# Seven-product stage: low parts of the first pair, weight sums and bank-freeing sums in another place and order

## The diff under test

1. In the first pair the low parts of the weights of P5, P6, P4 and P7 (`w_low(3)` to `w_low(6)`) and P7's low part of x1 move from GpSimd to VectorE; VectorE takes all low parts in the order in which TensorE takes the products. GpSimd waits for all seven low weights before it goes on with the second pair.
2. The low part of P6 and of P4 is cut with its three blocks first and its last block second, that of P7 in two halves; TensorE waits at the block where each cut begins. ScalarE's high parts are put in the same order.
3. The weight sums of the first pair come ahead of `t_first` of the last block of x1, and ScalarE's first two weight splits ahead of scaling a block. The first two weight sums for the second pair come later: behind P7's low parts.
4. In the last pair VectorE takes the sum that frees a down-projection bank (`c11`) ahead of the others, and the input splits of the down projection are reordered to t = 0, 1 (both halves) ahead of t = 2.

```diff
 
         def u_at(q, t, half):
 
-            return 6 * q + (2 * t + half if q else 3 * half + t) + 1
+            return 6 * q + (2 * t + half if q else (0, 2, 1, 3, 4, 5)[2 * t + half]) + 1
 
         def sets_stored(q, s):
             return 16 * sum(k % 3 == s for k in range(8 * q + 8))
...
             o, half = {"P5": (0, 0), "P7": (0, 1), "P4": (1, 0), "P6": (1, 1)}[name]
             return x1[:].rearrange("p (k e) (h t) -> p e h k t", e=2, h=2)[:, o, half]
 
-        T_CUTS = {"P5": (slice(0, 2), slice(2, 4)), "P6": (slice(3, 4), slice(0, 3)), "P4": (slice(3, 4), slice(0, 3)), "P7": (slice(0, 4),)}
+        T_CUTS = {"P5": (slice(0, 2), slice(2, 4)), "P6": (slice(0, 3), slice(3, 4)), "P4": (slice(0, 3), slice(3, 4)), "P7": (slice(0, 2), slice(2, 4))}
 
         def t_source(name, k):
             if name in ("P4", "P6") and k.start == KH - 1:
...
                     if o < KD - 2:
                         split_lo(pool, n0, n0 + 2 + 2 * i)
                     if o == KD - 1:
-                        for x in range(6):
+                        for x in range(3):
                             up_lo(x)
-                        for i, k in enumerate(T_CUTS["P7"]):
-                            wait_again(pool, "t_hi", 7 + i)
-                            G.tensor_tensor(tL[:, T_AT["P7"], k], t_source("P7", k), tH[:, T_AT["P7"], k].bitcast(F32), ALU.subtract).then_inc(again("t_lo_pool"), 1)
-                        up_lo(6)
                     pool.wait_ge(sem("x1_squared"), o + 2)
                     G.tensor_tensor(sq_sum, sq_sum, sq_of(o), ALU.add).then_inc(sem("sq_added"), 1)
                     pool.wait_ge(sem("sq_added"), o + 2)
+            wait_again(pool, "uw_lo", 7)
             for x in range(7, 7 * NU):
                 up_lo(x)
             for n in range(N_MLP, N_LAST + 2):
...
                 up_hi(3)
                 copies(0, "P3")
                 up_hi(4)
+                t_hi("P6", 0)
                 wait_again(act, "t_sum", 5)
-                for i in range(2):
-                    t_hi("P6", i)
+                t_hi("P6", 1)
                 up_hi(5)
+                t_hi("P4", 0)
+                wait_again(act, "t_sum", 6)
+                t_hi("P4", 1)
+                up_hi(6)
+                t_hi("P7", 0)
                 wait_again(act, "t_sum", 7)
-                for i in range(2):
-                    t_hi("P4", i)
-                t_hi("P7", 0)
-                up_hi(6)
+                t_hi("P7", 1)
 
             for i in range(0, KD // 2):
                 for j in range(2):
                     n0, o = N_OUT + j, 2 * i + j
-                    if o:
-                        scaled(o - 1)
                     if o == KD - 1:
                         for x in range(2):
                             up_hi(x)
+                    if o:
+                        scaled(o - 1)
                     for t in range(NG):
                         done(act, n0 + 2 * i, t)
                         A.activation(x1[:, bass.ds(o, 1), TN * t:TN * t + TN], dense[t][:, 0:TN].rearrange("p (o t) -> p o t", o=1), ACT.Copy).then_inc(sem(f"d_free{t}"), 1)
...
                 k = slice(KH * half, KH * half + KH)
                 A.activation(uH[:, k, TN * t:TN * t + TN], u_in[:, t, k], ACT.Copy).then_inc(sem("u_hi"), 1)
 
-            for t in range(NG):
-                u_hi(0, t, 0)
+            u_hi(0, 0, 0)
+            u_hi(0, 1, 0)
             down_hi(N_MLP)
-            for t in range(NG):
-                u_hi(0, t, 1)
+            u_hi(0, 0, 1)
+            u_hi(0, 1, 1)
+            u_hi(0, 2, 0)
+            u_hi(0, 2, 1)
             down_hi(N_MLP + 1)
             for q in range(3):
                 for m in range(8):
...
                         chV.link(dve, t_first(i - 1))
                         t_rest(i - 1).then_inc(again("t_sum"), 1)
                     if o == KD - 1:
-                        wait_again(dve, "t_sum", 3)
-                        t_first(i).then_inc(again("t_sum"), 1)
                         w_first(0)
                         w_second(0)
                         w_third(0)
+                        wait_again(dve, "t_sum", 3)
+                        t_first(i).then_inc(again("t_sum"), 1)
                     for t in range(NG):
                         dve.wait_ge(sem(f"d_free{t}"), n0 + 1 + 2 * i)
                     for t, (c, n) in enumerate(cuts):
...
                 wait_again(dve, "t_hi", nth)
                 V.tensor_tensor(tL[:, T_AT[name], k], t_source(name, k), tH[:, T_AT[name], k].bitcast(F32), ALU.subtract).then_inc(again("t_lo"), 1)
 
+            def w_low(x):
+                name = split_of(0)[x]
+                wait_again(dve, "uw_hi", x + 1)
+                wait_again(dve, "uw_lo", x)
+                V.tensor_tensor(ring(WL, 0, name), w_operand(0, name), ring(WH, 0, name).bitcast(F32), ALU.subtract).then_inc(again("uw_lo"), 1)
+
             wait_again(dve, "g_set", KD)
             V.tensor_tensor(t_odd[:, TH:T], x_odd[:, TH:T], x1[:, KD - 2, 0:TH], ALU.subtract).then_inc(again("t_sum"), 1)
             t_lo(1, "P5", 0)
             wait_again(dve, "t_sum", 5)
             V.tensor_tensor(t_odd[:, 0:TH], t_odd[:, TH:T], x_odd[:, 0:TH], ALU.subtract).then_inc(again("t_sum"), 1)
+            w_low(3)
             t_lo(2, "P5", 1)
-            V.tensor_tensor(x1[:, KD - 2, TH:T], x_odd[:, TH:T], x1[:, KD - 2, TH:T], ALU.subtract).then_inc(again("t_sum"), 1)
+            w_low(4)
             t_lo(3, "P6", 0)
             t_lo(4, "P6", 1)
+            V.tensor_tensor(x1[:, KD - 2, TH:T], x_odd[:, TH:T], x1[:, KD - 2, TH:T], ALU.subtract).then_inc(again("t_sum"), 1)
+            w_low(5)
             t_lo(5, "P4", 0)
             t_lo(6, "P4", 1)
 
...
                     u_low(0, 0, 0)
                     u_low(0, 1, 0)
                     for c, x in enumerate(sets):
-                        u3(c, x, 5 + 3 * c)
+                        c11(c, x, 5 + 4 * c)
+                        if c:
+                            u_low(0, 0, 1)
+                        u3(c, x, 6 + 4 * c)
                         wait_again(dve, "part_read", 4 * p + 3 + c)
-                        used(V.tensor_tensor(x[:, 1, 0], x[:, 1, 0], held[:, 1, c], ALU.subtract), p, 7 + 3 * c)
+                        used(V.tensor_tensor(x[:, 1, 0], x[:, 1, 0], held[:, 1, c], ALU.subtract), p, 8 + 4 * c)
+                    u_low(0, 1, 1)
                     u_low(0, 2, 0)
-                    u_low(0, 0, 1)
-                    for c, x in enumerate(sets):
-                        c11(c, x, 11 + c)
-                    u_low(0, 1, 1)
                     for c, x in enumerate(sets):
                         wait_again(dve, "u_part", u_part(p, "P3", c))
                         used(V.tensor_tensor(x[:, 0, 1], x[:, 0, 1], bank("P3", c), ALU.add), p, 13 + c)
                     u_low(0, 2, 1)
                     squares()
                     return
-                w_first(p + 1)
+                if p:
+                    w_first(p + 1)
                 if 8 <= p < 8 + NG:
                     u_scaled(0, p - 8)
                 for c, x in enumerate(sets):
...
                 if p == 1:
                     for t in range(2):
                         mean_square(t)
-                w_second(p + 1)
+                if p:
+                    w_second(p + 1)
                 for c, x in enumerate(sets):
                     wait_again(dve, "u_part", u_part(p, "P6", c))
                     used(V.tensor_tensor(x[:, 1, 1], held[:, 0, c], bank("P6", c), ALU.add), p, 5 + 2 * c)
                     used(V.tensor_tensor(x[:, 0, 1], x[:, 0, 1], x[:, 1, 1], ALU.add), p, 6 + 2 * c)
+                if p == 0:
+                    w_low(6)
+                    t_lo(7, "P7", 0)
+                    t_lo(8, "P7", 1)
+                    w_first(1)
+                    w_second(1)
                 if p == 1:
                     mean_square(2)
                 if 2 <= p < 2 + NG:
...
                     if p == c == 0:
                         if name in ("P1", "P3") and k in (0, KH - 1):
                             pe.wait_ge(sem("h_lo"), 42 + KD - (k == 0 or name == "P1"))
-                        if name == "P5" and k % 2 == 0:
-                            wait_again(pe, "t_lo", 1 + k // 2)
-                        if name in ("P6", "P4") and k == 0:
-                            wait_again(pe, "t_lo", 4 if name == "P6" else 6)
-                        if name == "P7" and k == 0:
-                            wait_again(pe, "t_lo_pool", 1)
+                        for i, cut in enumerate(T_CUTS[name] if name in T_AT else ()):
+                            if k == cut.start:
+                                wait_again(pe, "t_lo", 2 * ("P5", "P6", "P4", "P7").index(name) + i + 1)
                     for i, (w, x) in enumerate(((wH, xH), (wH, xL), (wL, xH))):
                         ins = PE.matmul(BANKS[name][c][:, 0:QN], w[:, k], x[:, k, cols], start=(k == 0 and i == 0),
```

(7 more changed lines are left out.)

## The computation

```python
def hybrid_layer(x, ...):
...
    x = x + merged @ w_out
    h2 = rms_norm(x, norm2)
    x = x + jnp.square(jax.nn.relu(h2 @ w_up)) @ w_down
    return x, new_win, s_new.astype(x.dtype), new_conv
```

## Baseline

| what | value |
|---|---|
| median of three runs | 1783.57 us (1782.88 to 1784.99) |
| profiled execution, its own time | 1781.15 us |
| its span in the trace | 1779.4 us |
| TensorE matmuls, busy | 1725.0 us (97%) |
| VectorE busy | 875.3 us (49%) |
| ScalarE busy | 631.7 us (36%) |
| GpSimd busy | 487.3 us (27%) |
| chain that ended last, TensorE's share | 90% |
| seven-product stage (L2632), first and last start | 1048.8 to 1389.2 us |
| down projection (L2672), first start | 1392.7 us |

### One profiled run, no edit

One profiled execution on the slowest core, in us unless ns is written; L12 is line 12 of the kernel. 1 busy time (PEld: TensorE's weight loads), 2 busy tenths in 40 slices (PEclk: granted clock), 3 DMA queues, 4 the chain that ended last, 5 costly groups with the idle time before them and its releaser, 6 DMA issues.

```text
span 1779.4 us, 33835 instructions
## 1 busy us (share of the span) xinstructions
PE 1725.0 (97%) x14232; PEld 1674.0 (94%) x14232; DVE 875.3 (49%) x1678; ACT 631.7 (36%) x1348; POOL 487.3 (27%) x281
## 2 busy tenths in 40 slices
PE   7999999999999999999899998999999999999997
PEld 6899999989989999898899988999999999999997
DVE  6832824715613123334863477767865534252523
ACT  6623523523434344444344452222222202020313
POOL 1131131221311111111155355444444222222410
PEclk9999999999999999999999999999999999999999
DMA  6333233223425335568344434447534714141212
GB/s 169 99 84 94 64 88 103 76 65 98 107 75 167 117 125 158 174 200 254 106 158 140 137 97 140 136 146 218 176 124 121 248 41 146 48 145 48 72 36 86
DMA packets 275188, 217.32 MB, mean 122 GB/s; under 512 B 22038, under 2 KB 262147, under 8 KB 274652
## 3 DMA queue, kind: packets, MB, share of 16 engines
q1 hardware_dynamic: 239708, 174.54, 32.9%
q10 hardware_dynamic: 35328, 40.62, 6.8%
HBM read 155.77 MB, written 69.78 MB: 127 GB/s over the span
## 4 chain that ended last, share of the span: by engine, by line
PE 90%; DVE 5%; issue 2%; ACT 1%; DMA 1%; POOL 1%; ACTq 0%; DVEq 0%; SPq 0%; POOLq 0%
PE dense L249 27%; PE dense L2672 16%; PE work L2632 11%; PE dense L211 10%; PE dense L2632 6%; PE dense L2703 5%; PE work L1549 2%; PE work L211 1%; PE work L1598 1%; PE work L1542 1%; PE work L1067 1%; PE work L1559 1%; PE work L1172 1%; PE work L1159 0%; PE work L2591 0%
## 5 line engine op out<-in xcount | busy, mean ns | idle before, releaser
L200 POOL TENSOR_TENSOR WL<-Wraw,WH 128x1024 fp32r<-128x1024 f32 (+1 forms) x90 | 225.5, 2506 | 954.6 <-ACT WH L195 836.0
L249 PE MATMUL dense<-hH,WH 128*128 128x352 f32 x1104 | 370.1, 335 | 0.5 <-POOL WL L200 0.5
L249 PE MATMUL dense<-hH,WL 128*128 128x352 f32 x1104 | 356.0, 323 | 0.0
L249 PE MATMUL dense<-hL,WH 128*128 128x352 f32 x1104 | 355.3, 322 | 0.0
L249 PEld LDWEIGHTS dense<-hH,WH 128*128 128x128 f32 x1104 | 208.3, 189 | 3.8 <-issue 0.8
L249 PEld LDWEIGHTS dense<-hL,WH 128*128 128x128 f32 x1104 | 208.9, 189 | 0.3
L249 PEld LDWEIGHTS dense<-hH,WL 128*128 128x128 f32 x1104 | 208.1, 188 | 0.0
L2672 PE MATMUL dense<-hH,WH 128*128 128x352 f32 x576 | 186.5, 324 | 3.2 <-DVE parts L2386 3.2
L2672 PE MATMUL dense<-hL,WH 128*128 128x352 f32 x576 | 185.3, 322 | 0.0
L2672 PE MATMUL dense<-hH,WL 128*128 128x352 f32 x576 | 185.1, 321 | 0.0
L195 ACT ACTIVATE WH<-Wraw 128x1024 fp32r<-128x1024 f32 (+1 forms) x91 | 94.3, 1036 | 231.0 <-PE dense L2672 218.2
(11 more groups left out here) (445 smaller groups left out, 3885.3 us busy)
## 6 DMA issues: line engine op xcount, KB each, us to landing
Wraw<-in_w_in SPq DMA_DIRECT2D x51, 512.0 KB, 4.2
x<-u_scratch SPq DMA_DIRECT2D x12, 1408.0 KB, 7.1
Wraw<-in_w_down SPq DMA_DIRECT2D x30, 512.0 KB, 3.7
u_scratch<-parts SPq DMA_DIRECT2D x44, 264.0 KB, 2.9
cache<-in_cache_win SPq DMA_DIRECT2D x20, 512.0 KB, 7.3
qkv_scratch<-fill ACTq DMA_DIRECT2D x54, 176.0 KB, 2.0
raw<-qkv_scratch SPq DMA_DIRECT2D x6, 1584.0 KB, 10.4
Wnext<-in_w_up SPq DMA_DIRECT2D x16, 512.0 KB, 5.4
```

Of the source, the lines that this page charges most:

```text
L200: G.tensor_tensor(WL[:, s, 0:k], raw[:, s, 0:k], WH[:, s, 0:k].bitcast(F32), ALU.subtract).then_inc(sem("w_split"), 1)
L249: ins = PE.matmul(dense[t][:, 0:TN], w[:, s, k, :], x[:, k, TN * t:TN * t + TN], start=(k == 0 and i == 0), stop=(k == KD - 1 and i == 2))
```

## Expected

TensorE was taken to set the end, its work fixed, so only waits and clock could give time. First pair 4.5 us, end of last pair 4.9: 1783.6 - 4.5 - 4.9 = 1774.2 us, range 1770.5 to 1778.5.

## Measured

The edit saved 0.65% of the run time.

The kernel after took 1771.32 us (median of four runs, 1769.74 to 1774.03) against 1783.22 us before (1781.34 to 1784.99). The ratio is 0.9935, 95% interval 0.9918 to 0.9952. The profiled execution took 1770.21 us, with a span of 1768.4 us.

What follows compares the result with a forecast made beforehand.

Steps and rivals of the forecast that it cites:

- TensorE's waits are the only place to gain: Around the change TensorE's work is fixed and sets the end, so time can only come from its waits and its clock.
- each would shrink by VectorE's quiet rates: First pair, VectorE at its quiet rate: P6 almost without wait, P4 near 1064.5 instead of 1070.5, P7 near 1071.5 instead of 1078.2.
- The wait of about 4 us left before P7: First pair: VectorE carries four weight splits and P7's low parts, so about 4 us of wait stays, probably with slow clock behind.
- The first pair's size: First pair of products: an estimated gain of 4.5 us.
- Its reason: First pair: GpSimd stays out until VectorE has written the seventh low weight; P4's low part took 6.32 us beside GpSimd.
- an order by need: First pair: the change orders VectorE's queue by need; no separate size was given.
- The end of the last pair: Last pair: VectorE can do the sums freeing the first two banks while P2 and P3 run; nearly all 4.9 us go.
- The clock term: Behind the last pair's 3.25 us wait TensorE runs at 0.85, costing 0.15 x 11.3 = 1.7 us more.
- The way to no gain: Second pair's weight sums come late, its P3 waits about 5 us with lowered clock behind; then about 1783 us.

## Afterwards

### Why the prediction was right, and which of its reasons was not

The forecast was 1774.2 us in a range of 1770.5 to 1778.5; 1771.32 us were measured, 11.9 us less than before where 9.4 were forecast.

Cause of the outcome: TensorE lost two sets of waits that VectorE's queue had imposed. In the first pair of products the stretch from its first matmul to the second pair's fell from 32.46 to 27.66 us (3.4 of the 4.80 us are waits, 8.45 us of them before and 5.08 after, and most of the rest is clock: 24 matmuls at the slow level before, 12 after); at the end of the last pair the 3.25 us wait for the sums that free the down projection's banks went (from the second pair's P2 to the down projection 302.27 us instead of 305.68). Either part was timed alone. The first pair's part alone took 1774.75 us against 1781.6 us (ratio 0.9951), the last pair's part alone 1777.66 us (ratio 0.9975). The product of the two ratios is 0.9926, against 0.9935 (0.9918 to 0.9952) measured for the whole: within the noise the two gains add up.

Step by step:

- That TensorE's waits are the only place to gain, and that each would shrink by VectorE's quiet rates: right. The forecast put P4 at 1064.5 and P7 at 1071.5 us. They started at 1062.12 and 1068.83, in an execution in which the stage began 1.84 us earlier, so at 1063.96 and 1070.67 in the times of the trace before. The wait of about 4 us left before P7 measured 3.56 us. A second one of 1.19 us, at P7's third block, was not forecast, and the slow clock came behind that one (first matmul 0.59 us).
- The first pair's size, 4.5 us: right, 4.80 us. It was given without a sum. It came out although its reason was only half right, because P4's and P7's starts were counted along the new queue, its order included.
- Its reason, that the gain comes from keeping GpSimd out while VectorE writes low parts: only about half of it. This is the step that was wrongly weighted. With the four low weights and P7's low part all back on GpSimd and only the orders kept, the stretch up to the second pair's P2 was 35.78 us, against 38.30 before and 33.50 with the whole change: the orders alone hold 2.5 of 4.8 us (set against 39.83 us, which a second trace with the old first pair took, 4.0 of 6.3). Most of that, 2.1 us, is one piece. VectorE used to take the second pair's weight sums ahead of and between the reads that free P7's banks; with these sums alone put later in the kernel before, the stretch was 36.19 us and the 2.13 us wait before P7 was gone. The 0.4 us left for the other orders and the cuts lie within the scatter. The prediction spoke of an order by need, but gave it no term of its own.
- The rest, 2.3 us, comes with the work taken off GpSimd, and in these traces only when both pieces go: with the low weights alone put back the stretch was 36.01 us, with P7's low part alone 35.37, with both 35.78. Each time some of VectorE's low parts stand behind a GpSimd operation (528 columns took 1.80 us with the low weights back and 2.97 with P7's low part back, instead of 0.70) in a queue on which TensorE waits. The finer split is within the scatter of single traces, 1.5 us for the same code.
- The end of the last pair, 4.9 us = 3.25 of wait + 1.7 of clock: the wait was right, 3.41 us by the traces. The clock term was too firm. It was read from one trace; with the same 3.25 us wait the granted clock behind it was 0.85, 1.00 and 0.74 in three executions. From the start of the down projection to the end of the span these three took 386.66, 384.82 and 387.86 us, and the five traces with the new last pair 385.71 to 385.94. So the change left this stretch anywhere from 2.1 us shorter to 1.1 us longer: with the new order all five show a grant of 1.00 at the start, and all five meet the new wait, 0.67 us after the change.
- The way to no gain, sums of the second pair so late that its P3 waits about 5 us: it did not happen; that P3 has no wait in the trace after. The mechanism is real but small: with GpSimd's old load and the new order that wait was 0.79 us.
- The gap between 9.4 and 11.9 us: of the 11.0 us between the two traces 1.84 lie ahead of anything that the change touches, which leaves 9.2. The rest is scatter between executions: the interval of the ratio reaches from 8.6 to 14.6 us, and the kernel before itself had medians from 1780.4 to 1783.2 us in the comparisons of this study.

### What to carry to other kernels

When an engine that is half idle over the whole kernel is full in one short stage, cost its queue there entry by entry: work for the next stage that stands ahead of a read which frees a bank is paid by the engine that waits for the bank. Putting it later cost little here: with the change nothing, and 0.79 us at the second pair's P3 where GpSimd kept all its work. Before moving work between two engines that slow each other, add up both of their operations as one queue; here a weight split of 1.3 us on GpSimd held up VectorE, which does the same split in 0.7 us. And before a seam is closed, look at what the now earlier engine meets next: here 0.67 us came back one block later.

### What the runs showed of the hardware beyond what was expected

The granted clock after one and the same wait is not one number. Behind the 3.25 us wait at the down projection three executions show mean grants of 0.85, 1.00 and 0.74 over 11.3 us; the lowest is the trace of the kernel of before with the second pair's sums put later:

```profile
1387.10:1398.40 11.30, 11.26 (x54) 11.29 (x55) 8.84 (x9) 0.00 (x0) 1.70 (x1) 0.74 0.54 187
```

In the five executions without that wait the grant there is 1.00.

Behind a wait of 3.70 us in the first pair the matmuls of 264 columns started every 0.22 us (the 1.2 GHz level) instead of every 0.12 us (near 2.4 GHz); with the same code and the same waits 24 of them ran at that level in one execution and 39 in another. So a gain that consists of clock alone should be counted as a range that begins at zero.
